# First mixer of a hybrid trunk: row vectors spread to all partitions by DMA through HBM, and the causal mask set by GpSimd

**Profiler page.** The page is one execution under the profiler, slowest core; times in us unless marked ns, Lnnn a source line. Parts: engine busy times, 40 slices in busy tenths (PEclk is TensorE's granted clock), DMA queues, the critical chain, the costliest instruction groups (busy, mean ns, idle before and its releaser), DMA issues.

```text
span 2325.1 us, 35506 instructions
## 1 busy us (share of the span) xinstructions
PE 2303.7 (99%) x12626; PEld 1977.1 (85%) x12626; DVE 1759.0 (76%) x2187; ACT 940.4 (40%) x1146; POOL 172.6 (7%) x173
## 2 busy tenths in 40 slices
PE   9999999999999999999999999999999999999998
PEld 7578888888888888888888888888888888888887
DVE  6757789888878888788987767788887666656665
ACT  2011443544334443344455554544443344433442
POOL 0000005200000000000410000250000000000012
PEclk9999999999999999999999999999999999999999
DMA  9999778677777777777877666576775555555554
GB/s 398 421 390 385 287 296 322 222 284 277 295 281 285 271 283 295 283 276 273 325 288 272 257 257 244 218 270 247 287 283 212 182 196 184 196 181 187 191 205 156
DMA packets 86619, 619.83 MB, mean 267 GB/s; under 512 B 10264, under 2 KB 10520, under 8 KB 11544
## 3 DMA queue, kind: packets, MB, share of 16 engines
q1 hardware_dynamic: 85680, 617.79, 69.9%
q10 hardware_dynamic: 872, 1.15, 0.1%
HBM read 616.80 MB, written 2.10 MB: 266 GB/s over the span
## 4 chain that ended last, share of the span: by engine, by line
PE 94%; DMA 3%; DVE 2%; issue 0%; ACT 0%; SPq 0%; DVEq 0%
PE ps L1295 50%; PE ps L1293 12%; PE ps L1298 12%; PE ps L1240 7%; PE ps L1227 4%; DMA adaw<-ada_dram 2%; PE ps L1204 2%; PE ps L1251 1%; PE ps L1257 1%; DVE adaw L796 1%; DMA x<-xT_dram 1%; PE ps L1187 1%; DVE wlow L787 0%; PE ps L1358 0%; PE ps L1442 0%
## 5 line engine op out<-in xcount | busy, mean ns | idle before, releaser
L575 ACT ACTIVATE whigh<-raw 128x1024 fp32r<-128x1024 f32 (+1 forms) x692 | 721.0, 1043 | 1003.5 <-PE ps L1295 969.1
L787 DVE TENSOR_TENSOR wlow<-raw,whigh 128x1024 fp32r<-128x1024 f32 (+1 forms) x692 | 841.1, 1218 | 275.0 <-ACT whigh L575 262.2
L1295 PE MATMUL ps<-hn,whigh 128*128 128x512 f32 x3232 | 1018.4, 396 | 0.0
L1295 PE MATMUL ps<-mid,whigh 128*128 128x512 f32 x1856 | 585.0, 396 | 1.1 <-issue 0.6
L1295 PEld LDWEIGHTS ps<-hn,whigh 128*128 128x128 f32 x3232 | 493.2, 189 | 0.2
L1293 PE MATMUL ps<-hn,wlow 128*128 128x256 f32 x1616 | 449.7, 278 | 0.0
L1298 PE MATMUL ps<-hn,wlow 128*128 128x256 f32 x1616 | 448.1, 277 | 0.0
L796 DVE CUSTOM_DVE_ANT_0 adaw<-adaw,cact 128x2048 f32<-128x2048 f32 x152 | 353.9, 2330 | 25.0 <-DMA adaw<-ada_dram 25.0
L1293 PEld LDWEIGHTS ps<-hn,wlow 128*128 128x128 f32 x1616 | 303.3, 188 | 73.9
L1298 PEld LDWEIGHTS ps<-hn,wlow 128*128 128x128 f32 x1616 | 303.8, 188 | 69.3
L1295 PEld LDWEIGHTS ps<-mid,whigh 128*128 128x128 f32 x1856 | 283.4, 189 | 2.4 <-issue 1.5
(11 more groups left out here) (225 smaller groups left out, 1455.5 us busy)
## 6 DMA issues: line engine op xcount, KB each, us to landing
raw<-wts_dram SPq DMA_DIRECT2D x386, 1024.0 KB, 4.8
adaw<-ada_dram SPq DMA_DIRECT2D x152, 1024.0 KB, 6.7
adaw_more<-ada_dram SPq DMA_DIRECT2D x24, 1024.0 KB, 10.6
raw<-ada_dram SPq DMA_DIRECT2D x16, 1024.0 KB, 12.5
work<-wts_dram SPq DMA_DIRECT2D x6, 1024.0 KB, 12.1
x<-xT_dram SPq DMA_DIRECT2D x4, 512.0 KB, 11.6
out_dram<-x SPq DMA_DIRECT2D x4, 512.0 KB, 2.7
cact<-c_row_dram SPq DMA_DIRECT2D x1, 1024.0 KB, 4.9
```

Source lines behind the costliest of these rows:

```text
L575: act.activation(whigh[:, (2 * s + h) % 4, 0:width], raw[:, place, h * HALF:h * HALF + width], ACT.Copy)\
L787: dve.tensor_tensor(wlow[:, half, 0:width], raw[:, place_of(s, skips), h * HALF:h * HALF + width], whigh[:, half, 0:width].bitcast(F32), A ...
L1295: ins = pe.matmul(ps[:, bank(kind, s), :], whigh[:, half, w], src[:, kk, :, :], start=kk == 0, stop=kk == kts - 1, skip_group_check=True)
```

**Starting point.**

| | before |
|---|---|
| time, median of 3 | 2325.98 us (2325.57 to 2325.98) |
| the profiled execution's own time / its span | 2326.88 / 2325.1 us |
| TensorE matmul busy | 2303.7 us, 99% of the span |
| VectorE busy | 1759.0 us, 76% |
| ScalarE busy | 940.4 us, 40% |
| GpSimd busy | 172.6 us, 7% |
| chain that ended last | PE 94%, DMA 3%, DVE 2% |
| 160 to 190 us: TensorE busy, DMA share | 30.00 of 30 us, 1.01 |
| 190 to 220 us: TensorE busy, DMA share | 30.00 of 30 us, 1.01 |
| 280 to 310 us: TensorE, VectorE busy, DMA share | 30.00, 23.05 us, 0.66 |

**Task.**

```python
proj = h @ w_in                        # x_branch, y_branch, q, k, v, o, input gate, forget gate
# per head, over positions t (query) and s (key), s <= t:
w_intra = exp(bcum[t] - bcum[s] + li[s] - m_t)       # decay row (by t) + column (by s)
s   = (q @ k.T) * w_intra              # causal: 0 where s > t
num = s @ v
den = s.sum(-1)
h   = num / maximum(abs(den), exp(-m_t))             # exp(-m_t): the floor row
hb  = h * rsqrt(mean(h * h) + EPS) * m_norm_g * sigmoid(o)   # one root per head and token
mix = concatenate([rglru(conv(x_branch)) * gelu(y_branch), hb])
x   = x + gate * (mix @ w_out)
```

**Modification.** The decay row and the floor row of each head (work rows 6 and 7, 4 partitions) are written by a ScalarE-queue transfer to a scratch tensor in HBM, and read back by four transfers, one for each head, that repeat them on all 128 partitions in `mid_space`. The same is done later with the roots' reciprocals. The matmuls that spread these rows are gone, and so is the mask matmul of the heads: GpSimd sets the masked weights to zero after the exponential. The floor's exponential is taken earlier, from SBUF.

```diff
-           11: [("head", 4)], 12: [("lru", 0)], 13: [("head_roots", None)], 14: [("lru", 1)], 15: [("mlstm_out", None)],
+           11: [("head", 4)], 12: [("lru", 0)], 13: [("head_roots", None)], 14: [("lru", 1)], 
...
-FULL_ACT_FIRST = {11: [("head", 4)], 13: [("lru_roots", 0)], 15: [("lru_roots", 1)], ...
+FULL_ACT_FIRST = {3: [("rows_spread", None)], 11: [("head", 4)], 13: [("lru_roots", 0)], 15: [("rstd_rows", None), ("lru_roots", 1)], ...
-FULL_ACT = {1: [("gate_rows", None)], 3: [("head", 0)], ...
+FULL_ACT = {1: [("gate_rows", None)], 2: [("rows_out", None)], 3: [("head", 0)], ... 15: [("rstd_spread", None)], ...
...
+        decay_row = mid_space[:, 0:HM, :, :]
+        head_rstd = flat(mid_space[:, HM:HM + 2, :, :].rearrange("p a b t -> p (a b) t")).rearrange("p (h t) -> p h t", h=HM)
+        decay_rows_dram = rows[:, 0:2 * T]
+        head_rows_dram = rows[:, 2 * T:3 * T]
...
 # GpSimd
+                elif name == "head":
+                    pool.wait_ge(S["m_weights"], c + 1)
+                    for block in (slice(0, P), slice(T, T + P)):
+                        m = m_weight[:, block]
+                        pool.affine_select(out=m, in_=m, compare_op=ALU.is_ge, fill=0.0, base=0,
+                                           pattern=[[1, P]], channel_multiplier=-1).then_inc(S["m_masked"], 1)
...
 # ScalarE
+                elif name == "rows_out":
+                    act.wait_ge(S["decay_rows"], 1)
+                    act.dma_start(decay_rows_dram, work[0:HM, 32:34, :].rearrange("p a t -> p (a t)")).then_inc(S["rows_written"], 16)
+                elif name == "rows_spread":
+                    act.wait_ge(S["rows_written"], 16)
+                    for h in range(HM):
+                        act.dma_start(decay_row[:, h, :, :].rearrange("p a t -> p (a t)"), decay_rows_dram[h:h + 1, :].to_broadcast([P, 2 * T]))\
+                           .then_inc(S["rows_spread"], 16)
+                elif name == "rstd_rows":
+                    act.wait_ge(S["m_rstd_rows"], 1)
+                    act.dma_start(head_rows_dram, row(6)).then_inc(S["rstd_written"], 16)
+                elif name == "rstd_spread":
+                    act.wait_ge(S["rstd_written"], 16)
+                    for h in range(HM):
+                        act.dma_start(head_rstd[:, h, :], head_rows_dram[h:h + 1, :].to_broadcast([P, T])).then_inc(S["m_rstd_spread"], 16)
                 elif name == "head":
                     if c:
...
-                        act.activation(m_floor, ps[:, 6, 0:T], ACT.Exp).then_inc(S["m_floor_ready"], 1)
                         act.activation(den, den, ACT.Abs).then_inc(S["m_den_abs"], 1)
                     if c < HM:
-                        act.wait_ge(S["m_scores_raw"], c + 1)
-                        act.wait_ge(S["gate_cols_read"], 1)
-                        act.activation(m_weight[:, 0:T], ps[:, 4, 0:T], ACT.Exp, bias=gcol[:, 0, c:c + 1])
-                        act.activation(m_weight[:, T:T + P], ps[:, 4, T:T + P], ACT.Exp, bias=gcol[:, 1, c:c + 1])\
+                        if c:
+                            act.wait_ge(S["m_scored"], c)
+                        else:
+                            act.wait_ge(S["gate_cols_read"], 1)
+                            act.wait_ge(S["rows_spread"], 16 * HM)
+                        act.activation(m_weight[:, 0:T], decay_row[:, c, 0, :], ACT.Exp, bias=gcol[:, 0, c:c + 1])
+                        act.activation(m_weight[:, T:T + P], decay_row[:, c, 0, P:T], ACT.Exp, bias=gcol[:, 1, c:c + 1])\
                            .then_inc(S["m_weights"], 1)
+                        act.activation(decay_row[:, c, 1, :], decay_row[:, c, 1, :], ACT.Exp).then_inc(S["m_floor_ready"], 1)
...
 # VectorE
-                        link(dve.tensor_tensor(m_floor, ps[:, 6, T:2 * T], m_floor, ALU.max))
+                        link(dve.tensor_tensor(m_floor, ps[:, 6, T:2 * T], decay_row[:, c - 1, 1, :], ALU.max))
...
-                        dve.wait_ge(S["m_weights"], c + 1)
+                        dve.wait_ge(S["m_scores_raw"], c + 1)
+                        dve.wait_ge(S["m_masked"], 2 * c + 2)
...
-                    dve.wait_ge(S["m_rstd_spread"], 1)
+                    dve.wait_ge(S["m_rstd_spread"], 16 * HM)
...
-                                                 ps[:, 4 + j // 4, j // 2 % 2 * T:j // 2 % 2 * T + T],
+                        dve.scalar_tensor_tensor(O[:, j, :], O[:, j, :], mng[:, j:j + 1], head_rstd[:, j // 2, :],
...
 # TensorE
-                        pe.matmul(ps[:, 6, 0:T], head_row(h), row(7), start=True, stop=True, skip_group_check=True)
...
-                        pe.matmul(ps[:, 4, 0:T], head_row(h), row(6), start=True, stop=False, skip_group_check=True)
-                        pe.matmul(ps[:, 4, T:T + P], head_row(h), row(6)[:, P:T], start=False, stop=False, skip_group_check=True)
-                        pe.matmul(masked_blocks(4), ident_r[:, :], mask(0), start=False, stop=True, skip_group_check=True)
...
-                elif name == "mlstm_out":
-                    pe.wait_ge(S["m_rstd_rows"], 1)
-                    for h in range(HM):
-                        ins = pe.matmul(ps[:, 4 + h // 2, h % 2 * T:h % 2 * T + T], head_row(h), row(6), start=True, stop=True)
-                    ins.then_inc(S["m_rstd_spread"], 1)
...
+    rows = nc.dram_tensor("rows_dram", (HM, 3 * T), F32, kind="Internal").ap()
```

More of the change, by code:

```diff
@@ L79 @@
 FULL_PE = {0: [("gate_sums", None)], 1: [("gate_rows", None)], 3: [("head", 0)], 5: [("head", 1)], 7: [("head", 2)], 9: [("head", 3)],
-           11: [("head", 4)], 12: [("lru", 0)], 13: [("head_roots", None)], 14: [("lru", 1)], 15: [("mlstm_out", None)],
+           11: [("head", 4)], 12: [("lru", 0)], 13: [("head_roots", None)], 14: [("lru", 1)],
            16: [("lru", 2)], 18: [("lru", 3)]}
-FULL_ACT_FIRST = {11: [("head", 4)], 13: [("lru_roots", 0)], 15: [("lru_roots", 1)], 17: [("lru_roots", 2)], 18: [("lru_out", 0)],
+FULL_ACT_FIRST = {3: [("rows_spread", None)], 11: [("head", 4)], 13: [("lru_roots", 0)], 15: [("rstd_rows", None), ("lru_roots", 1)], 17: [("lru_roots", 2)], 18: [("lru_out", 0)],
                   19: [("lru_roots", 3), ("lru_out", 1)], 20: [("lru_out", 2), ("lru_out", 3)], 21: [("lru_out", 4)],
                   22: [("lru_out", 5)], 23: [("lru_out", 6)]}
-FULL_ACT = {1: [("gate_rows", None)], 3: [("head", 0)], 5: [("head", 1)], 7: [("head", 2)], 9: [("head", 3)], 12: [("lru", 0)],
-            13: [("head_roots", None)], 14: [("lru", 1)], 16: [("mlstm_low", None), ("lru", 2)], 18: [("lru", 3)],
+FULL_ACT = {1: [("gate_rows", None)], 2: [("rows_out", None)], 3: [("head", 0)], 5: [("head", 1)], 7: [("head", 2)], 9: [("head", 3)], 12: [("lru", 0)],
+            13: [("head_roots", None)], 14: [("lru", 1)], 15: [("rstd_spread", None)], 16: [("mlstm_low", None), ("lru", 2)], 18: [("lru", 3)],
             23: [("lru_out", 7)]}
@@ L229, in raw_start_next, with bass_trunk @@
     return last and units >= 0
-def bass_trunk(nc, xT, c_row, wts, ada, ada_b, norm_g, wgate, conv, lru_w, lru_b, lam, gate_b, mnorm_g, out):
+def bass_trunk(nc, xT, c_row, wts, ada, ada_b, norm_g, wgate, conv, lru_w, lru_b, lam, gate_b, mnorm_g, rows, out):
     with ExitStack() as ctx:
@@ L269, in bass_trunk @@
         minus_r = sb("minus_r", [P, P], F32R)
-        with nc.sbuf_tensor("ident", [P, P], F32) as ident, nc.sbuf_tensor("shut", [P, 2, P], F32) as shut:
+        with nc.sbuf_tensor("ident", [P, P], F32) as ident, nc.sbuf_tensor("shut", [P, P], F32) as shut:
             pass
         ident_r = sb("ident_r", [P, P], F32R)
-        shut_r = sb("shut_r", [P, 2, P], F32R)
+        shut_r = sb("shut_r", [P, P], F32R)
         with nc.sbuf_tensor("tri", [P, P], F32) as tri:
@@ L300, in bass_trunk @@
             masks_ready gates_summed gate_halves gate_rows forget_abs forget_exp forget_log
-            decay_rows gate_cols gate_cols_read m_scores_raw m_weights m_scored m_products m_floor_ready m_den_abs m_normed
+            decay_rows rows_written rows_spread rstd_written gate_cols gate_cols_read m_scores_raw m_weights m_masked m_scored m_products m_floor_ready m_den_abs m_normed
             m_squared m_square_summed m_meansq m_roots m_rstd_rows m_rstd_spread m_gated m_out m_high
@@ L369, in masked_blocks, with mask @@
             return ps[:, b, :].rearrange("p (a t) -> p a t", a=2)[:, :, 0:P]
-        def mask(j):
-            return shut_r[:, j:j + 1, :].to_broadcast([P, 2, P])
+        def mask():
+            return shut_r[:, :].rearrange("p (a t) -> p a t", a=1).to_broadcast([P, 2, P])
         wg = work[:, 30, 0:8 * KT].rearrange("p (k g) -> p k g", g=8)
@@ L506, in _ @@
             pool.memset(epsb[:, :], EPS).then_inc(S["consts_ready"], 1)
-            pool.memset(shut[:, :, :], NEVER).then_inc(S["pool_chain"], 1)
+            pool.memset(shut[:, :], NEVER).then_inc(S["pool_chain"], 1)
             pool.memset(pick[:, :, :], 0.0).then_inc(S["pool_chain"], 1)
@@ L516, in _ @@
```

(25 more changed lines are left out.)

**Forecast.** TensorE was taken to set the time: 2325.98 - 9.0 = 2317.0 us if all is kept, 2318.9 us with some 2 us of waiting for the recurrence input. Predicted 2318.5 us, range 2316.3 to 2322.5.

**After the run.** The kernel needs nearly the same time, 0.26% more.

The changed kernel takes 2331.7 us (2329.97 to 2335.25, 8 runs) against 2326.07 us before (2324.83 to 2327.62): ratio 1.0026, interval 1.0017 to 1.0035. It is 5.6 us slower, not 7.5 us faster.

The account below looks back on a forecast made before the run.

Parts of the forecast that it names:

- What TensorE saves: On TensorE's path, removed floor rows, decay-row spreads with mask, and roots' spread: 4 x 0.62 + 4 x 1.16 + 1.92 = 9.0 us.
- the price of the roots' copies: Four ScalarE-issued copies before the gated heads' scaling: 4.7 us, as the quickest weight load, landing near 285.
- The wait itself: At the recurrence input behind VectorE's scaling: ready near 289, wanted by TensorE at 286.8, so some 2 us of waiting.
- likely case: Whole kernel: 9.0 us saved, some 2 us given back at the recurrence input, 2318.9 us, less if copies land sooner.
- slow case: First head's write and spread each take 14.7 us, weight loads queue, TensorE idles some 15 us: 2332 us; slower 0.06.

**Why the prediction was wrong.**

**The cause.** The changed kernel is 5.6 us slower because TensorE twice stands still for rows that come by transfer: 3.36 us before the first head's products and 7.39 us before the third pair of recurrence products, and then loses 1.94 and 2.99 us at half clock, 15.7 us in all, against 9.8 us of its own work that the change removes (15.7 - 9.8 = 5.9 us). With each head waiting for its own row alone, and the roots' transfers issued one chunk earlier, the same bytes and masks gave 2317.97 us, 13.7 us less than the changed kernel and 8.1 us less than the one before.

**What TensorE saves: right.** The prediction took 9.0 us off TensorE's path for the spread and mask matmuls. Measured were 9.8 us; each head's first product, behind a removed matmul, also became shorter (0.43 for 0.63 us).

**The step that failed** is the price of the roots' copies. The wait itself was foreseen rightly: VectorE's scaling needs the copies, and TensorE needs the recurrence input that stands behind the scaling. But the copies were put at the time of the quickest weight load, 4.7 us, so that TensorE "waits some 2 us". They took 10.2 us from first issue to use, 5.5 us more, and TensorE waited 7.39 us and then lost 2.99 us at half clock. Four small copies were priced at the shortest time of one large load, with the queues and three more copies left out. With the roots' spread put back to matmuls alone, the kernel took 2323.5 us, 8.2 us less (in that run's trace the half clock behind the first stop was absent too).

**The first head was put at nothing in the likely case.** The prediction had the decay rows' write and copies matter only if each took 14.7 us. Measured, the write took 5.2 us and the four copies 18.0 us, and ScalarE waited for all four before it used the first; that cost 3.36 + 1.94 = 5.3 us. The first head's own copy was there after about 8.6 us: with a wait for that copy alone, TensorE didn't stop and the kernel took 2325.87 us, 5.8 us less. The row "min/median/max" of the weight loads held the warning, a median of 9.0 us at a DMA share of 1.01.

**The half clock was not in the sum.** 4.9 of the 15.7 us come after the stops, not in them.

**The sum put right.** The prediction's likely case was 2318.9 us. The second stop with its half clock cost 10.4 instead of 2 us, the first 5.3 us instead of nothing, and the matmuls gave 9.8 instead of 9.0 us: 8.4 + 5.3 - 0.8 = 12.9 us more, so 2331.8 us, against 2331.7 us measured.

**The chain that the slow case feared didn't form.** The prediction's slow case said 2332 us, by TensorE idling some 15 us for weight chunks held up behind the first mask. That this is so near the measured 2331.7 us is a coincidence. VectorE did stand at the first mask (15.7 us), and loads for the conditioning units were held up behind it (the load queue waited for VectorE up to 11.6 us at a time, before up to 1.6 us), but TensorE never waited for a weight chunk; it idled 3.4 us there, not 15. All TensorE waits from the first of the 24 chunks to the output projection are the two for rows.

**Why the copies are slow** is shown for the first spread: with ten of the 1 MB loads around it made 128 KB, the write took 1.4 instead of 5.2 us and the four copies 8.4 instead of 18.1 us, and the kernel took 2326.46 us. The roots' copies were not run without their neighbours. What is shown of them is that their place in ScalarE's program made the wait: the reciprocals were ready at 270.1 us, the write was issued at 280.15 behind the recurrence's activations, and the copies at 283.17 behind an eviction. Issued one chunk earlier, with each head waiting for its own row in both kernels, the copies still took 6.8 to 9.0 us each, but TensorE's wait fell to 1.21 us and the time from 2325.87 to 2317.97 us.

**What stays open.** The variant with both repairs, a wait for each head's own row and the roots' transfers one chunk earlier, was expected at 2316.0 us and took 2317.97 us. Of these 2 us, 1.21 us are probably VectorE arriving late at the recurrence input and 0.7 us a wait for a weight split at the output projection, where its chain runs through adaLN loads; neither was tried by itself. The GpSimd masks were not run alone. In the first head's chain they take 0.55 us of the 3.36 us stop; the second head's two masks took 4.38 us by the trace, but TensorE waits before no other head's products than the first's.

**What to carry to other kernels.**

A matmul that spreads a row cost under a microsecond on the path here; a row sent through HBM costs nothing only if its whole round, write and copy, issued where the issuing engine really gets to it, lands before the last moment of need. Price the round by the median landing of transfers in that stage, not by the quickest, add the copies queued ahead of the one that is needed, and let each consumer wait for its own copy. Count the half clock that may follow a stop as part of it: here it made 4.9 of 15.7 us, though it didn't follow every stop.

**What the runs showed of the hardware.**

In the changed kernel the four copies of 256 KB landed 8.5, 11.3, 14.0 and 16.7 us after their issues, which lay some 0.45 us apart. So they landed about 3.2 us apart, which is some 83 GB/s (an estimate: 262,144 bytes in 3.2 us), while all queues together moved 405 to 421 GB/s. The view of the ScalarE queue's transfers (to landing, min/median/max), of the first two copies and of the last two:

```profile
DMA to landing us min/median/max: 8.5/9.9/11.3
...
DMA to landing us min/median/max: 14.0/15.3/16.7
```

The same for all four copies of that spread, with fewer loads beside it:

```profile
DMA to landing us min/median/max: 5.9/6.2/7.0
```

The second queue didn't wait for the first to run dry, but got only a part of the engines: from 165 to 200 us its packets took 15.6% of the 16 engines' time, those of the other queue 83.4%. The Trainium skill, "DMA: Bandwidth & Descriptors", section "Queues, rings and completion order", says that each DMA engine takes turns between the queues packet by packet; both queues moving at once agrees with it, and no run here varied the packet size.

The clock: after the stops of 3.36 and 7.39 us in the changed kernel the granted clock fell to half. After one of 3.15 us, in the kernel with the roots' spread put back to matmuls, it stayed at 1.00, and the first head's products there took 2.88 us (197.25 to 200.13, by the chain), against 4.56 us in the changed kernel and 2.62 us without a stop. So about 0.3 of the 1.94 us came with a stop at full clock too. The windows of the kernel with the roots put back, the stop and the stretch behind it:

```profile
194.10:197.20 3.10, 0.00 (x0) 0.00 (x0) 0.57 (x2) 1.64 (x5) 0.54 (x2) 1.00 1.02 423
197.20:201.00 3.80, 3.75 (x21) 3.45 (x22) 3.80 (x3) 1.38 (x4) 0.35 (x1) 1.00 0.85 330
```
